# Four expert-weight tiles multiplied between the token groups of the spread stage, in an fp32 two-block network on one Trainium2 core

**Profiler page.** How to read it: one execution, slowest core, us unless ns; L and a number is a source line. 1 busy time by engine, 2 the same in 40 slices (tenths; PEclk the granted TensorE clock), 3 DMA queues, 4 the chain that set the end, 5 groups by cost and what they waited for, 6 DMA issues and landing times.

```text
span 5043.8 us, 66329 instructions
## 1 busy us (share of the span) xinstructions
PE 4823.9 (96%) x27081; PEld 4086.2 (81%) x27081; DVE 3058.1 (61%) x5116; ACT 1882.0 (37%) x2804; POOL 1284.5 (25%) x1009
## 2 busy tenths in 40 slices
PE   7999999998899999999899999999999899989999
PEld 7888888788778989898678887888888678767787
DVE  4545465689857989996543635356667534444555
ACT  3444422234933333333452425233223443352332
POOL 1111000036845666662230013100000210130000
PEclk8999999999999999999899999999999999999999
DMA  4111124422468999995102111213232112212222
GB/s 164 51 47 63 39 82 145 166 86 84 193 243 311 344 344 346 345 340 197 61 16 74 41 53 39 74 72 118 105 121 98 50 48 69 67 41 100 92 92 75
DMA packets 161532, 642.52 MB, mean 127 GB/s; under 512 B 13888, under 2 KB 64080, under 8 KB 110672
## 3 DMA queue, kind: packets, MB, share of 16 engines
q1 hardware_dynamic: 116752, 473.48, 26.1%
q0 software_dynamic: 42400, 161.66, 8.7%
q10 hardware_dynamic: 2080, 3.15, 0.2%
HBM read 596.04 MB, written 36.70 MB: 125 GB/s over the span
## 4 chain that ended last, share of the span: by engine, by line
PE 83%; DVE 7%; ACT 4%; DMA 2%; issue 2%; POOL 1%; SPq 0%; ACTq 0%; DVEq 0%; POOLq 0%
PE banks L281 70%; PE banks L3114 3%; PE banks L3232 2%; PE banks L3205 2%; DVE oa L2350 1%; PE banks L1049 1%; DVE low L230 1%; ACT P L3149 1%; DMA X<-ctxT_in 1%; ACT high L215 1%; PE banks L407 1%; PE banks L360 1%; PE banks L981 1%; PE banks L1040 1%; DVE nt L532 1%
## 5 line engine op out<-in xcount | busy, mean ns | idle before, releaser
L230 DVE TENSOR_TENSOR low<-raw,high 128x2048 fp32r<-128x2048 f32 (+2 forms) x333 | 733.9, 2205 | 692.7 <-ACT high L215 671.7
L281 PE MATMUL banks<-UH,high 128*128 128x512 f32 (+2 forms) x2816 | 1042.6, 370 | 32.8 <-DVE UL L522 12.9
L281 PE MATMUL banks<-UL,high 128*128 128x512 f32 (+2 forms) x2816 | 1014.8, 360 | 0.0
L281 PE MATMUL banks<-UH,low 128*128 128x512 f32 (+2 forms) x2816 | 1014.7, 360 | 0.0
L215 ACT ACTIVATE high<-raw 128x2048 fp32r<-128x2048 f32 (+3 forms) x341 | 619.9, 1818 | 709.7 <-PE banks L281 338.4
L281 PEld LDWEIGHTS banks<-UH,high 128*128 128x128 f32 (+1 forms) x2816 | 533.0, 189 | 140.7 <-issue 50.9
L281 PEld LDWEIGHTS banks<-UH,low 128*128 128x128 f32 (+1 forms) x2816 | 533.2, 189 | 87.1
L281 PEld LDWEIGHTS banks<-UL,high 128*128 128x128 f32 (+1 forms) x2816 | 533.5, 189 | 79.0 <-issue 1.2
L281 PE MATMUL banks<-UpH,high 128*128 128x384 f32 (+1 forms) x1152 | 397.1, 345 | 5.8 <-POOL low L243 5.0
L281 PE MATMUL banks<-UpH,low 128*128 128x384 f32 (+1 forms) x1152 | 396.0, 344 | 0.0
L281 PE MATMUL banks<-UpL,high 128*128 128x384 f32 (+1 forms) x1152 | 395.9, 344 | 0.0
(11 more groups left out here) (450 smaller groups left out, 9703.8 us busy)
## 6 DMA issues: line engine op xcount, KB each, us to landing
raw<-uT_in SPq DMA_DIRECT2D x64, 1024.0 KB, 6.2
raw<-ev_in SPq DMA_DIRECT2D x64, 1024.0 KB, 8.6
raw<-up_in SPq DMA_DIRECT2D x44, 1024.0 KB, 4.8
raw<-ada_in SPq DMA_DIRECT2D x40, 1024.0 KB, 4.8
gd<-stage SPq DMA_DIRECT2D x12, 2048.0 KB, 6.5
gt<-gd SPq DMA_DIRECT2D x32, 768.0 KB, 13.3
side<-ada_in SPq DMA_DIRECT2D x24, 1024.0 KB, 10.8
raw<-gate_in SPq DMA_DIRECT2D x24, 1024.0 KB, 4.8
```

The source lines that it names most:

```text
L230: v.e.tensor_tensor(k.low[j % RAW][:, 0:w], k.raw[j % RAW][:, 0:w], k.high[i % SPL][:, 0:w].bitcast(F32), ALU.subtract).then_inc(*v.inc("w ...
L281: ins = pe.e.matmul(out, x, y, start=start and i == 0 and j == 0, stop=stop and i == n - 1 and j == 2)
```

**Starting point.**

| what | value |
|---|---|
| time, median of 3 runs | 5048.9 us (5041.62 to 5050.24) |
| span of the profiled execution | 5043.8 us |
| TensorE busy | 4823.9 us (96%) |
| VectorE busy | 3058.1 us (61%) |
| ScalarE busy | 1882.0 us (37%) |
| GpSimd busy | 1284.5 us (25%) |
| high part of a tile, ScalarE (page, mean) | 1818 ns |
| low part of a tile, VectorE (page, mean) | 2205 ns |
| first one-hot `oa` of the spread stage | 1243.1 us |
| last copy of a token group (`stage`) starts | 1377.4 us |
| u tile copied from its bank ("early", median) | 491 ns, 2 for each tile |

**Task.**

```python
def peer(h, wq, k1, k2, u, v):
    """PEER: 8 retrieval heads; product-key top-16 x top-16 -> top-16 of 256 candidates;
    softmax gates; expert e contributes g_e * v_e * gelu(u_e . x)."""
    ...
    def expert_block(args):
        xb, eb, gb = args
        act = jax.nn.gelu(jnp.einsum("pd,ped->pe", xb, jnp.take(u, eb, axis=0)), approximate=False)
        return jnp.einsum("pe,ped->pd", (gb * act).astype(v.dtype), jnp.take(v, eb, axis=0))
```

**Change tried.**

`u` tiles 9 to 12 are multiplied inside the spread stage. Each tile is cut into 16 units (two output halves, eight contraction chunks) of three matmuls; a unit stands behind three of every four token groups, from group 4 to group 88. `u` tile 13 takes the place behind the spread that tile 9 had. The groups use six banks instead of eight, the other two hold the units' sums. ScalarE's two one-hot passes are interleaved: the second pass of one token is issued behind the first pass of the next, or behind a group's copy. ScalarE makes four high parts and eight copies more in the spread stage; the low parts there are made by VectorE (tiles 11 and 13, and `v` tile 0) and GpSimd (tile 12); GpSimd makes that of tile 10 at the end of retrieve, where VectorE made that of `v` tile 0. The experts stage has `u` products from iteration 14 on, and its gathered rows begin at iteration 13 and are laid over 44 iterations instead of 48. The results of tiles 12 and 13 lie in the part of `Up` that belongs to the last 128 tokens.

```diff
--- before.py
+++ after.py
@@ -32,8 +32,9 @@
 
 
 
-NE = 10
-EARLY_LOW = {("u", n) for n in range(NE) if n not in (5, 7)}
+NE = 14
+SPREAD_U = (9, 10, 11, 12)
+EARLY_LOW = {("u", n) for n in range(NE) if n not in (5, 7, 11, 13)}
 
 
 class Tally:
@@ -1820,6 +1821,7 @@
 
 def peer_plan(k):
     m = k.m
+    u2 = m.top
     k.U2 = m.pair("Up", [128, KC, TX])
     k.own = Net()
     k.own.x = m.sb("ownx", [128, D])
@@ -1846,7 +1848,9 @@
     k.stage = [m.sb("stage", [128, 128, BT]) for _ in range(2)]
     last = m.sb("early", [128, 4, TD // 2])
     assert k.R.end <= m.top
-    k.early += [m.sb("early", [128, 4, TD // 2]) for _ in range(NE - 8)] + [last]
+    k.early += [m.sb("early", [128, 4, TD // 2]) for _ in range(2)] + [last]
+    k.early += [m.sb("early", [128, 4, TD // 2]) for _ in range(2)]
+    k.early += [m.over(u2 + i * KC * TX * 4, f"early_u{i}", [128, KC, TX], F32)[:, :, TD:TX] for i in range(2)]
     m.top = top
     k.gt = [m.sb("gt", [128, TD // BT, 4, BT]) for _ in range(2)]
     k.acts = [m.pair("act", [128, 2, TD]) for _ in range(2)]
@@ -1953,7 +1957,7 @@
     pe.mark("retrieve")
 
 
-EARLY_BANKS = (2, 0, 2, 0, 2, 0, 6, 2, 0, 0)
+EARLY_BANKS = (2, 0, 2, 0, 2, 0, 6, 2, 0, 6, 6, 6, 6, 6)
 
 
 def early_pe(k, n):
@@ -1964,16 +1968,25 @@
             *k.pe.inc("mm", ("u", n, i), *([("tile", u.j)] if i else [])))
 
 
-def early_act(k, n):
+def early_act(k, n, parts=(0, 1)):
     a = k.act
-    for i in range(2):
+    for i in parts:
         a.wait_ge("mm", ("u", n, i))
-        a.e.activation(k.early[n][:, 2 * i:2 * i + 2, :], halves(k.B[EARLY_BANKS[n] + i][:, 0:TD]), ACT.Copy).then_inc(
-            *a.inc("early", (n, i)))
-
-
-def halves(x):
-    return x.rearrange("p (a b) -> p a b", a=2)
+        a.e.activation(early_part(k, n, i), parted(n, k.B[EARLY_BANKS[n] + i][:, 0:TD]), ACT.Copy).then_inc(*a.inc("early", (n, i)))
+
+
+def early_part(k, n, i):
+
+    a = early_cut(n)
+    return k.early[n][:, a * i:a * i + a, :]
+
+
+def early_cut(n):
+    return 3 if n >= 12 else 2
+
+
+def parted(n, x):
+    return x.rearrange("p (a b) -> p a b", a=early_cut(n))
 
 
 def retrieve_act(k):
@@ -2237,6 +2250,7 @@
             steps_pool(k, h)
     early_low_pool(k, 8)
     early_low_pool(k, 9)
+    early_low_pool(k, 10)
     g.mark("retrieve")
 
 
@@ -2269,7 +2283,7 @@
 
 
 def retrieve_sp(k):
-    turn_sp(k, 8 + NE - 1)
+    turn_sp(k, 8 + SPREAD_U[0])
 
 
 
@@ -2295,13 +2309,29 @@
     return out
 
 
+UNITS = {4 + s // 3 * 4 + s % 3: s for s in range(2 * KC * len(SPREAD_U))}
+
+
+def unit_at(q):
+
+    s = UNITS.get(q)
+    return (SPREAD_U[s // 16], s // KC % 2, s % KC) if s is not None else None
+
+
+def turned_at(q):
+
+    s = UNITS.get(q, 0)
+    return SPREAD_U[s // 16] if s % 16 == 3 else None
+
+
 def spread_pe(k):
     pe = k.pe
+    u = None
     for q in range(TD // 4):
-        b = k.B[q % 8]
+        b = k.B[q % 6]
         pe.wait_ge("early", (8, 1))
-        if q >= 8:
-            pe.wait_ge("staged", q - 8)
+        if q >= 6:
+            pe.wait_ge("staged", q - 6)
         for i in range(4):
             t = 4 * q + i
             pe.wait_ge("hot_a", t)
@@ -2313,30 +2343,56 @@
                 pe.wait_ge("hot_pool", t)
             ins = pe.e.matmul(b[:, i * 128:(i + 1) * 128], k.ob[t % NOH][:], k.oa[t % NOH][:], start=True, stop=True)
             ins.then_inc(*pe.inc("mm", ("hot", t)))
+        if unit_at(q):
+            n, i, kk = unit_at(q)
+            if i == 0 and kk == 0:
+                u = view(take(k, ("u", n)), KC)
+            if kk == 0 and n > SPREAD_U[0]:
+                pe.wait_ge("early", (n - 1, i))
+            ins = project_part(k, k.B[6 + i][:, 0:TD], u, KC, 128 * i, k.U2, DENSE, kk, KC)
+            if kk == KC - 1:
+                ins.then_inc(*pe.inc("mm", ("u", n, i), *([("tile", u.j)] if i else [])))
     pe.mark("spread")
-    pe.wait_ge("staged", TD // 4 - 7)
+    pe.wait_ge("early", (SPREAD_U[-1], 1))
     early_pe(k, NE - 1)
 
 
+def second_act(k, t):
+    a, ob = k.act, k.ob[t % NOH]
+    a.wait_ge("hot_act", (t, 0))
+    a.e.activation(ob[:], ob[:], ACT.Relu, bias=k.one[:, 0:1], scale=-1.0).then_inc(*a.inc("hot_act", t))
+
+
 def spread_act(k):
+
     a = k.act
     a.after("retrieve", "pe", "dve", "pool")
+    open_t = None
     for what, t in spread_order():
         if what == "hot":
             if expert_engine(t) == "act":
-                ob = k.ob[t % NOH]
                 if t >= NOH:
                     a.wait_ge("mm", ("hot", t - NOH))
-                a.e.activation(ob[:], k.iota[:], ACT.Abs, bias=k.e2T[:, t:t + 1], scale=-1.0).then_inc(*a.inc("hot_act", (t, 0)))
-                a.wait_ge("hot_act", (t, 0))
-                a.e.activation(ob[:], ob[:], ACT.Relu, bias=k.one[:, 0:1], scale=-1.0).then_inc(*a.inc("hot_act", t))
+                a.e.activation(k.ob[t % NOH][:], k.iota[:], ACT.Abs, bias=k.e2T[:, t:t + 1], scale=-1.0).then_inc(
+                    *a.inc("hot_act", (t, 0)))
+                if open_t is not None:
+                    second_act(k, open_t)
+                open_t = t
         else:
             n, i0 = 4 * t // BT, 4 * t % BT
             a.wait_ge("mm", ("hot", 4 * t + 3))
             if n >= 2:
                 a.wait_ge(f"stored{n % 2}", n - 2)
-            a.e.activation(k.stage[n % 2][:, :, i0:i0 + 4], k.B[t % 8].rearrange("p (t i) -> p i t", t=4), ACT.Copy).then_inc(
+            a.e.activation(k.stage[n % 2][:, :, i0:i0 + 4], k.B[t % 6].rearrange("p (t i) -> p i t", t=4), ACT.Copy).then_inc(
                 *a.inc("staged", t))
+            if open_t is not None:
+                second_act(k, open_t)
+                open_t = None
+            if unit_at(t - 1) and unit_at(t - 1)[2] == KC - 1:
+                n, i, kk = unit_at(t - 1)
+                early_act(k, n, (i,))
+            if turned_at(t):
+                turn_act(k)
     a.mark("spread")
 
 
@@ -2351,6 +2407,8 @@
             *v.inc("hot_a", t))
         if expert_engine(t) == "dve":
             v.e.tensor_scalar(k.ob[t % NOH][:], k.iota[:], k.e2T[:, t:t + 1], None, ALU.is_equal).then_inc(*v.inc("hot_dve", t))
+        if t % 4 == 3 and turned_at(t // 4 - 4):
+            turn_dve(k)
     v.mark("spread")
 
 
@@ -2362,12 +2420,16 @@
             if t >= NOH:
                 g.wait_ge("mm", ("hot", t - NOH))
             g.e.tensor_scalar(k.ob[t % NOH][:], k.iota[:], k.e2T[:, t:t + 1], None, ALU.is_equal).then_inc(*g.inc("hot_pool", t))
+        if t % 4 == 3 and turned_at(t // 4 - 4) == 10:
+            early_low_pool(k, 12)
     g.mark("spread")
 
 
 def spread_sp(k):
     sp = k.sp
     for n in range(TD // BT):
+        if n in (1, 3, 6, 8):
+            turn_sp(k)
         sp.wait_ge("staged", (n + 1) * BT // 4 - 1)
         sp.e.dma_start(k.dram["gd"][n], k.stage[n % 2][:].rearrange("p i t -> p (i t)")).then_inc(
             *sp.inc(f"stored{n % 2}", n, by=16))
@@ -2379,8 +2441,8 @@
 
 NT = 64
 NSIDE = 24
-NDOT = 48
-DOT0, DOTLAG = 9, 6
+NDOT = 44
+DOT0, DOTLAG = 13, 6
 
 
 def side_at(n):
@@ -2446,8 +2508,7 @@
 
 def own_gelu_act(k, n):
     a, S = k.act, k.own
-    if n > DOT0 and (n - DOT0) % DOTLAG == 0 and n <= DOT0 + NDOT:
-        g = (n - DOT0) // DOTLAG - 1
+    for g in [g for g in range(NSLOT // 16) if DOT0 - (-16 * (g + 1) * NDOT // NSLOT) == n]:
         a.wait_ge("own_dot", 16 * g + 15)
         a.e.activation(S.w[:, 16 * g:16 * g + 16], S.dot[:, 16 * g:16 * g + 16], ACT.Gelu).then_inc(*a.inc("own_gelu", g))
 
@@ -2518,13 +2579,13 @@
             for i in range(2):
                 if n < NE:
                     a.wait_ge("early", (n, i))
-                    u = k.early[n][:, 2 * i:2 * i + 2, :]
+                    u = early_part(k, n, i)
                 else:
                     a.wait_ge("mm", ("u", n, i))
-                    u = halves(k.B[i][:, 0:TD])
+                    u = parted(n, k.B[i][:, 0:TD])
                 if n:
                     a.wait_ge("act_lo", (n - 1, i))
-                a.e.activation(halves(k.ge[i][:]), u, ACT.Gelu).then_inc(*a.inc("gelu", (n, i)))
+                a.e.activation(parted(n, k.ge[i][:]), u, ACT.Gelu).then_inc(*a.inc("gelu", (n, i)))
                 a.wait_ge("weighed", (n, i))
                 if n >= 2:
                     a.wait_ge("mm", ("v", n - 2))
```

**Effect.** Change in run time: -0.54%.

The changed kernel takes 5020.3 us (median of 4 runs, 5014.7 to 5024.9) against 5046.8 us of the kernel before, run beside it (5041.6 to 5050.2): ratio 0.9946, 95% interval 0.9933 to 0.9958, so 21 to 34 us less.

A forecast was written before the change was run, and what follows sets the result against it. TensorE was taken to bound the experts stage, with ScalarE tightest in the spread stage. The terms -33 - 2 + 3 + 1 = -31 us gave a forecast of 5018 us, between 5006 and 5036 us.

The forecast's parts named there:

- Four tiles out of the experts stage: Experts stage: four u tiles of 8.3 us each leave it, taking 33 us off the path.
- The spread stage, forecast 3 us longer: Spread stage: all four engines nearly full and coupled by 16 buffers, so about 3 us longer.
- 13 us saved against 10.4 us added: ScalarE in the spread stage: interleaving saves 13 us over 120 tokens; four high parts and eight copies add 10.4 us.
- The start of the spread stage, forecast 2.2 us earlier: Ahead of the spread stage: GpSimd takes over a low part, so VectorE starts 2.2 us earlier.
- The tail behind the spread: Behind the spread stage: last store, reload and first v tile stay as they were.
- The denser gathers hide behind TensorE: Late experts stage: VectorE about 96%, DMA share about 0.95, both still hidden behind TensorE, with 1 us allowed.
- The strongest way to the other side: Denser experts stretch: DMA and VectorE can't carry it, TensorE waits 1 us in each of 44 iterations; time 5062 us.

**Why the prediction was right in sum, and which of its steps were not.**

**The main cause.** The kernel became 26.5 us faster because four `u` tiles were taken out of a stage in which TensorE never rests, and put, three matmuls at a time, into gaps of TensorE in the spread stage, which other engines pace. The experts stage went from 988.2 to 957.5 us, and the spread stage stayed at 134.9 and 134.8 us. With the same units in four blocks instead of 64 gaps the spread stage took 164.2 us and the kernel 5047.5 us: no gain at all.

**Four tiles out of the experts stage, forecast 33 us: right.** A matmul of 384 columns every 0.173 us, 48 in a tile, makes 8.3 us. Measured were 30.7 us. Of the missing 2.5 us, 1.4 us are two waits in the stretch with the denser gathers, for which 1 us was allowed; about 0.7 us are the start of the stage, where the granted clock was 0.81 over 13.9 us after and 0.86 over 13.5 us before; the rest is not accounted for. Three more kernels have this same stage behind a different spread stage, and theirs took 955.3, 956.0 and 956.4 us, with waits of 0.4, 0.4 and 1.3 us: 31 to 33 us less than before.

**The spread stage, forecast 3 us longer: it stayed the same, and two large terms cancel.** With the interleaving alone (ScalarE issues the second one-hot pass of a token behind the first pass of the next) the kernel before needed 124.7 us for it, 10.3 us less. The units, their high and low parts and copies put 10.2 us back. The interleaving is what keeps the tiles free of cost: without it the changed kernel's stage took 146.2 us, and the kernel 5029.2 us. The forecast named ScalarE the tightest engine and estimated 13 us saved against 10.4 us added. It was so before, but once interleaved VectorE is the bound, busy 63.00 of 63 us, and what counts is VectorE's extra work; what VectorE alone would need for the stage was not in the forecast, and its 3 us is a judgement and no sum. The work can be summed: 124.7 us plus four low parts of 2.2 us is 133.5 us, and 133.5 us was measured when all four of the stage were on VectorE. (A low part is a vector subtraction that gives the low half of a weight tile.) In the changed kernel three are there, and GpSimd's one holds VectorE up for about 4.2 us: 124.7 + 6.6 + 4.2 = 135.5 us by the same sum, 134.8 us measured.

**The start of the spread stage, forecast 2.2 us earlier since GpSimd takes over the low part of a weight tile: wrong.** It is the step that failed. The way from the subtraction that begins the gates to the first one-hot got 2.3 us longer, from 24.2 to 26.5 us. VectorE was spared its low part of 2.28 us, but a `tensor_tensor` of its own, with two operands in SBUF, took 5.52 us instead of 1.23 us, since GpSimd's low part of 4.49 us had begun 0.05 us before. GpSimd's work was counted as free because it was another engine's, though the trace of the kernel before had a VectorE instruction of 5.60 us, median 1.22 us, beside GpSimd's earlier low parts. With that low part and the other that GpSimd had got given back to VectorE, the way was 24.2 us and the spread stage 133.5 us instead of 134.8 us: 3.7 us less in all, with more work on VectorE. The Trainium skill, page "SBUF — State Buffer", section "Who interferes with whom", states that a VectorE instruction with two SBUF inputs contends with a GpSimd instruction that reads SBUF, through a pair of ports that is locked to one of the two. The 5.52 us, which end 1.08 us behind GpSimd's low part, agree with that. The blocked one-hot of the spread stage, 4.55 us, is a `tensor_scalar` with one full SBUF input; the page names that operation among those that can contend when they run in a two-port mode, and that this one did is not shown by the trace.

**The tail behind the spread (last store, reload, first `v` tile) stays: right,** 18.5 us before and 17.7 us after.

**The denser gathers hide behind TensorE: right.** VectorE went from 91% to 95 to 97% and DMA from a share of 0.91 to 0.94 to 0.95, and TensorE lost 1.4 us in the whole stage. Both of its waits ended 0.1 us behind a low part of VectorE that had stood behind two products of gathered rows (3.2 us), so VectorE, and not a transfer, was late there. The strongest way to the other side, 1 us lost in each of 44 iterations, did not come. The later start of the gathered rows was needed, though: with the rows from iteration 9 again, where an iteration now has 8.4 us instead of 16.7 us, TensorE waited 7.9 us, the stage took 966.5 us and the kernel 5031.7 us.

The sum, 31 us forecast and 26.5 us measured (29.1 us between the two profiled executions), came out near because the errors were small beside the 33 us of the first term, and two of them had opposite signs: the start of the spread was 4.5 us worse than forecast and the stage itself 3 us better. That these two nearly cancel is luck.

**What to carry to other kernels.**

Work of the bounding engine can be hidden in a stage that other engines pace, if it is cut small: here pieces of 0.5 us cost nothing by themselves and pieces of 8.3 us cost as much as they saved. Nothing between was tried; that a piece has to be shorter than the lead of the pacing engines is my reading. Before such a move, look for what the pacing engine gains and loses: a wait between two dependent instructions is cheap to fill with the neighbour's instruction, and after that the next engine's extra work is the price. Work given from VectorE to GpSimd is not free by being on another engine: look in the trace for VectorE instructions that lengthen while it runs.

**What the runs showed of the hardware.**

- A GpSimd `tensor_tensor` of 128x2048 (4.5 us) held up one VectorE instruction for nearly its whole time: 5.52 us instead of 1.23 us, and 4.55 us instead of 0.34 us. With these low parts made on VectorE, in 2.28 us each, the first instruction took 1.23 us again and the longest of the others 0.47 us. GpSimd's small one-hots of 128x128 (0.62 us each, nearly without a gap) did not do so visibly: with the interleaving alone VectorE made its 19 one-hots of 16 tokens in 5.2 us (124.68 us / 24 blocks of 16 tokens) beside them.
- Two dependent ScalarE instructions of 128x128 stand 0.42 us apart, two independent ones 0.29 us. Filling the gap for 120 tokens took 10.3 us off a stage that ScalarE paced.
- After 10.0 us of waiting TensorE started the experts stage at its lower level: one matmul of 512 columns every 0.43 us (1.2 GHz) instead of 0.233 us (2.4 GHz); over the first 13.9 us the granted clock was 0.81. With the gathered rows from iteration 9 it fell to the lower level once more, for eight matmuls, about 1 us after it had gone on from a wait of 2.29 us, and not after a later one of 2.87 us. The Trainium skill, page "TensorE: Matmul & The Clock Gate", section "Wait — 56ns, not 53.3ns?", gives 426.7 ns and 215.7 ns for 512 columns back to back; the first agrees with these rows, the second is less than the 0.233 us that this fp32r sequence shows, with new weights for each matmul.
- DMA reached 364 GB/s at a share of 0.97 with gathers and plain loads mixed; TensorE's one wait in that stretch, 0.56 us, ended with a low part of VectorE and not with a transfer.
